# Transposing the attention outputs of a hybrid encoder block while they are loaded, instead of on TensorE

### What is the reference?

```python
def neighborhood_attention(q, k, v, rpb, meta_bias):
    ...
    return jnp.concatenate([out_m, out_g], axis=1).reshape(B, L, H * hd)

def mixer_layer(x, norm_g, w_in, w_pool, pool_scale, rpb, meta_bias, w_out):
    h = rms_norm(x, norm_g)
    proj = h @ w_in                                                     # (B, L, D_IN)
    ...
    u, g_pool, q, k, v, g_na = jnp.split(proj, splits, axis=-1)
    pool_out = pool_mixer(u, w_pool, pool_scale) * jax.nn.silu(g_pool)
    na_out = neighborhood_attention(q.reshape(shp), k.reshape(shp), v.reshape(shp),
                                    rpb, meta_bias) * jax.nn.silu(g_na)
    return x + jnp.concatenate([pool_out, na_out], axis=-1) @ w_out

def encode(x, ...):
    ...
    return rms_norm(h, final_g)[:, N_META:]
```

### Which lines change?

The load of a chunk's attention outputs becomes eight loads, one for each block of 128 channels, each of 512 tokens x 128 channels and with the DMA's transpose, all issued on SyncE (for chunk 0 too, whose other loads stay on GpSimd). The buffers `AB0` and `AB1` keep their places and sizes; their shape is now channels x block x tokens. The 32 products with the identity of a chunk are gone, and VectorE's product with the gate reads its first factor from `AB` in SBUF (bf16) and not from PSUM.

```diff
--- before.py
+++ after.py
@@ -286,10 +286,10 @@
         third += [('Y0', [128, D], F32, at('KR0')), ('Y1', [128, D], F32, at('KR0', 4096))]
         third += [('O0', [128, D], F32, at('VP0_0')), ('O1', [128, D], F32, at('VP0_2'))]
         third += [('UW0_4', [128, D], BF16, at('HTm')), ('junk3', [128, D], BF16, at('PM0'))]
-        third += [('AB1', [128, 4, D], BF16, at('QT0'))]
+        third += [('AB1', H1, BF16, at('QT0'))]
         third += [('UW1_%d' % k, [128, D], BF16, at('QT1', 2048 * k)) for k in range(5)]
         third += [('UW0_%d' % k, [128, D], BF16, at('QT2', 2048 * k)) for k in range(4)]
-        third += [('MIX', [128, 16, 512], BF16, at('PT0')), ('AB0', [128, 4, D], BF16, at('KR2'))]
+        third += [('MIX', [128, 16, 512], BF16, at('PT0')), ('AB0', H1, BF16, at('KR2'))]
         third.sort(key=lambda v: v[3])
         with ExitStack() as es:
             alloc(es, third, 0, 3)
@@ -340,9 +340,11 @@
                             out=UW[cs][k][0:avail, :], in_=u_d[r0:r0 + avail, :]),
                              reads=[('u_d', tt) for tt in range(r0 // 128, (r0 + avail - 1) // 128 + 1)],
                              writes=[('UW', cs, k), ('UW', cs, k, 'a')], dma=('UW', cs, k))
-                S.op(q, lambda e, cs=cs, t0=t0, nt=nt: e.dma_start(
-                    out=AB[cs][:, 0:nt, :], in_=at_d[t0 * 128:(t0 + nt) * 128, :].rearrange('(a p) f -> p a f', p=128)),
-                     reads=[('at_d', q, s_) for q in ((ci, ci + 1) if ci < 4 else (ci + 1, ci + 2)) for s_ in range(4)], writes=[('AB', cs)], dma=('AB', cs))
+                for fc in range(KC):
+                    S.op('sync', lambda e, fc=fc: e.dma_start(
+                        out=AB[cs][:, fc, :], in_=at_d[t0 * 128:t0 * 128 + 512, fc * 128:fc * 128 + 128], transpose=True),
+                         reads=[('at_d', q_, s_) for q_ in ((ci, ci + 1) if ci < 4 else (ci + 1, ci + 2)) for s_ in range(4)],
+                         writes=[('AB', cs, fc)], dma=('AB', cs, fc))
 
             def p3_pooled(ci, cc, pb):
                 s0, sn, t0, nt = p3chunks[ci]
@@ -395,13 +397,6 @@
                         S.op('tensor', lambda e, pg=pg, fc=fc, kc=kc, cs=cs, N=N: e.matmul(
                             banks[pg][:, 0:N], Wg[4 + fc // 2][:, kc, fc % 2 * 128:fc % 2 * 128 + 128], HT3[cs][:, kc, 0:N],
                             start=(kc == 0), stop=(kc == KC - 1)), reads=[('HT3_', cs), ('Wg', 4 + fc // 2)], writes=[PS(pg)])
-                    pa = nextbank()
-                    pab = banks[pa]
-                    for j in range(nt):
-                        S.op('tensor', lambda e, pab=pab, j=j, fc=fc, cs=cs: e.matmul(
-                            pab[:, j * 128:(j + 1) * 128], AB[cs][:, j, fc * 128:(fc + 1) * 128], ident[:],
-                            start=True, stop=True),
-                             reads=[('AB', cs), 'ident'], writes=[PS(pa)])
                     ts = st3['tcount'] % 2; st3['tcount'] += 1
                     S.op('scalar', lambda e, ts=ts, pg=pg, N=N: e.activation(out=TH[ts][:, 0:N], in_=banks[pg][:, 0:N],
                                                                             func=AF.Tanh, scale=0.5),
@@ -409,9 +404,9 @@
                     S.op('vector', lambda e, ts=ts, pg=pg, N=N: e.scalar_tensor_tensor(
                         out=SG[ts][:, 0:N], in0=TH[ts][:, 0:N], scalar=1.0, in1=banks[pg][:, 0:N],
                         op0=ALU.add, op1=ALU.mult), reads=[('TH', ts), PS(pg)], writes=[('SG', ts)])
-                    S.op('vector', lambda e, ts=ts, pab=pab, fc=fc, N=N: e.tensor_tensor(
-                        out=MIX[:, 8 + fc, 0:N], in0=pab[:, 0:N], in1=SG[ts][:, 0:N], op=ALU.mult),
-                         reads=[('SG', ts), PS(pa)], writes=[('MIX', 8 + fc)])
+                    S.op('vector', lambda e, ts=ts, fc=fc, N=N: e.tensor_tensor(
+                        out=MIX[:, 8 + fc, 0:N], in0=AB[cs][:, fc, :], in1=SG[ts][:, 0:N], op=ALU.mult),
+                         reads=[('SG', ts), ('AB', cs, fc)], writes=[('MIX', 8 + fc)])
             def p3_out(ci):
                 s0, sn, t0, nt = p3chunks[ci]
                 for j in range(nt):
```

### What does the profiler show before the change?

One profiled execution on the slowest core, in us unless ns is written; L12 is line 12 of the kernel. 1 busy time (PEld: TensorE's weight loads), 2 busy tenths in 40 slices (PEclk: granted clock), 3 DMA queues, 4 the chain that ended last, 5 costly groups with the idle time before them and its releaser, 6 DMA issues.

```text
span 1799.1 us, 39823 instructions; the slowest of 8 cores (1787.5 to 1799.1 us)
## 1 busy us (share of the span) xinstructions
PE 1711.1 (95%) x14216; PEld 891.3 (50%) x14216; DVE 998.5 (55%) x1893; ACT 823.5 (46%) x1231; POOL 107.7 (6%) x185
## 2 busy tenths in 40 slices
PE   4799999999999999998999999999999999999998
PEld 1344544444455554554555555444444444444443
DVE  2354534442465675665677775555665566546654
ACT  2346676331366764676666772332332233332332
POOL 1011021111000000000000010000000000000000
PEclk9899999999999999999999999999999999999999
DMA  9579788654545575576534457443144313441321
GB/s 264 199 222 282 230 238 247 196 160 153 161 124 154 147 201 143 143 182 163 128 115 125 149 159 252 170 170 121 58 162 170 146 56 139 170 158 65 118 94 59
DMA packets 111303, 287.64 MB, mean 160 GB/s; under 512 B 11203, under 2 KB 33219, under 8 KB 102535
## 3 DMA queue, kind: packets, MB, share of 16 engines
q1 hardware_dynamic: 66743, 169.45, 29.1%
q0 software_dynamic: 35152, 92.51, 18.4%
q10 hardware_dynamic: 9216, 23.14, 4.4%
HBM read 205.91 MB, written 100.90 MB: 171 GB/s over the span
## 4 chain that ended last, share of the span: by engine, by line
PE 85%; DMA 5%; ACT 3%; issue 3%; DVE 2%; SPq 1%; ACTq 0%; DVEq 0%; POOL 0%; POOLq 0%
PE bankpair L426 18%; PE bankpair L577 9%; PE bankpair L368 9%; PE bankpair L395 9%; PE bankpair L864 9%; PE bankpair L609 9%; PE bankpair L883 7%; PE bankpair L989 4%; PE bankpair L958 4%; DMA u_s<-sb_Us 2%; ACT sb_PT L964 2%; PE bankpair L556 1%; PE bankpair L977 1%; PE bankpair L356 1%; PE bankpair L401 1%
## 5 line engine op out<-in xcount | busy, mean ns | idle before, releaser
L964 ACT ACTIVATE sb_PT<-bankpair 128x1024 bf16<-128x1024 f32 (+1 forms) x368 | 318.6, 922 | 168.8 <-PE bankpair L958 83.1
L426 PE MATMUL bankpair<-sb_Wo,sb_MIX 128*128 128x512 bf16 x1536 | 333.5, 379 | 0.0
L970 DVE TENSOR_TENSOR sb_PT<-sb_PT,sb_FT 128x1024 bf16<-128x1024 bf16 (+1 forms) x264 | 175.2, 667 | 119.3 <-ACT sb_PT L964 117.7
L426 PEld LDWEIGHTS bankpair<-sb_Wo,sb_MIX 128*128 128x128 bf16 x1536 | 149.8, 98 | 178.4
L883 PE MATMUL bankpair<-sb_Wz,sb_HT 128*128 128x512 bf16 x768 | 201.8, 386 | 12.7 <-ACT sb_Us L215 10.7
L577 PE MATMUL bankpair<-sb_HT,sb_Wk 128*128 128x512 bf16 (+1 forms) x832 | 192.1, 386 | 8.0 <-DVE sb_Wk L213 4.3
L864 PE MATMUL bankpair<-sb_HT,sb_Wq 128*128 128x512 bf16 x768 | 191.7, 380 | 0.2
L609 PE MATMUL bankpair<-sb_Wv,sb_HT 128*128 128x512 bf16 x816 | 184.0, 379 | 0.0
L368 PE MATMUL bankpair<-sb_HT,sb_Wg 128*128 128x512 bf16 x768 | 182.6, 381 | 0.0
L395 PE MATMUL bankpair<-sb_HT,sb_Wg 128*128 128x512 bf16 x768 | 181.4, 379 | 0.0
L432 ACT ACTIVATE sb_junk<-sb_Y 128x1024 bf16<-128x1024 f32 x48 | 50.7, 1056 | 265.4 <-DVE sb_Y L429 265.4
(11 more groups left out here) (100 smaller groups left out, 1767.4 us busy)
## 6 DMA issues: line engine op xcount, KB each, us to landing
sb_X<-xall SPq DMA_DIRECT2D x51, 512.0 KB, 6.2
sb_XR<-xall SPq DMA_DIRECT2D x48, 512.0 KB, 6.0
y<-sb_O POOLq DMA_DIRECT2D x48, 512.0 KB, 5.2
sb_HT<-hT_s SPq DMA_DIRECT2D x23, 1024.0 KB, 8.5
sb_KR<-kT_s SPq DMA_DIRECT2D x14, 1024.0 KB, 8.0
sb_UW<-u_s SPq DMA_DIRECT2D x54, 256.0 KB, 10.0
kT_s<-sb_KTs POOLq DMA_DIRECT2D x13, 1024.0 KB, 8.5
v_s<-sb_Vs POOLq DMA_DIRECT2D x49, 260.0 KB, 3.5
```

The source lines that it names most:

```text
L426: S.op('tensor', lambda e, po=po, kc=kc, cg=cg, j=j: e.matmul(banks[po][:, :], MIX[:, kc, j * 128:(j + 1) * 128], Wo[kc // 4][:, kc % 4, c ...
L964: S.op('scalar', lambda e: e.activation(out=PT[ps][0:nk, bi, :, 0:n].rearrange('p (a b) q -> p a b q', a=2), in_=bank2[sp][0:nk, :].rearra ...
L970: S.op('vector', lambda e: e.tensor_tensor(out=PT[ps][0:nk, bi, :, 0:n], in0=PT[ps][0:nk, bi, :, 0:n], in1=bl['E'](hs), op=ALU.mult), read ...
```

### What were the times without the change?

| | |
|---|---|
| time, three runs | 1802.81, 1808.1 and 2061.82 us; median 1808.1 us |
| the profiled execution | 1800.71 us, span of its slowest core 1799.1 us |
| spans of the eight cores | 1787.5 to 1799.1 us, granted clock 0.987 to 0.991 |
| busy over the span | TensorE 1711.1 us (95%), its weight loads 891.3, VectorE 998.5, ScalarE 823.5, GpSimd 107.7 |
| 1105 to 1799 us (694.00 us) | TensorE busy 685.69 us, VectorE 390.20, ScalarE 206.31; granted clock 1.00; DMA engines busy 0.35, 126 GB/s |
| chain of waits, whole span | TensorE 85%, DMA 5%, ScalarE 3%, VectorE 2% |

### What was expected?

The prediction took TensorE to bound the last stage (busy 685.69 of 694.00 us). Its terms summed as 1808 - 21 + 5 = 1792 us, with a range of 1780 to 1855 us.

### What happened to the run time?

Run time went down by 0.59%.

The change takes 0.9941 of the time before (95% interval 0.9918 to 0.9965): 1791.31 and 1795.09 us, against 1799.51, 1802.81 and 1808.1 us. Two more of its runs (1896.75 and 2071.27 us), like the one of 2061.82 us before, had the cores of one die at a lower clock and are left out of the ratio. So it is faster by 0.6%, some 10 us, well within 2%.

A forecast was written before the change was run, and what follows sets the result against it.

The forecast's parts named there:

- What the products were worth: Last stage, TensorE's stream: removing 96 groups of four identity products at 0.22 us each saves 21 us.
- VectorE's cheaper operand: Last stage: VectorE reads bf16 from SBUF instead of PSUM; its work is in TensorE's shadow, worth nothing.
- The transposing loads hide: Last stage, SyncE's queue: a chunk's eight pieces could take 41 us and still hide in its 58.7 us.
- The loss at the start: Start of last stage: chunk 0's load, moved into SyncE's queue ahead of the last attention stores, costs an estimated 5 us.
- The way to the other side: Last stage: pieces at 8.1 us each make eleven chunks transfer-bound, adding about 200 us, near 1990 us; over 2% slower: 0.24.

### Why was the prediction right, and which term was off?

**The main cause.** The change is 0.6% faster because it takes 21.0 us of products with the identity out of TensorE's stream in the last stage, and gives 9.2 us of that back at the end of the attention, where chunk 0's eight transposing loads hold up the attention's last stores and, as the order of events has it, TensorE's instructions. With chunk 0 alone put back on the plain load and the identity, all but 0.5 us of the loss vanished and the kernel took 0.9905 of the time before; with plain loads throughout and the transposition left out, it took 0.9891.

**What the products were worth: right.** The forecast was 96 groups of four products at 0.22 us, 21 us, read from the distance of two neighbouring groups in the timeline and not from the group's busy time. By the last stage's length, in the mean of the cores, it was 714.9 - 693.9 = 21.0 us. The groups' busy time, 37.1 us for 384 products in the profile before, would have promised 2%.

**VectorE's cheaper operand: right that it is worth nothing.** It is not even cheaper: 692 ns from PSUM in float, 693 ns from SBUF in bf16, beside a second operand in float.

**The transposing loads hide: right in the steady state.** The forecast allowed eight of them up to 41 us in a chunk of 58.7. They took SyncE 13.0 to 17.5 us a chunk and landed 7.2 us after their issue in the median, and the last stage was as long with them as with plain loads (693.9 against 694.1 us). They are not free on the DMA engines: from 1195 to 1652 us, where SyncE's queue moved 44.2 MB either way, its packets took 39.3% of the engines' time, against 28.5% with plain loads in the place of all transposing ones: 49 us over eight chunks, or 6.2 us more a chunk. The Trainium skill, "Advanced Engine Details and Errata", section "X-Bar Transpose (TRN2)", says that transposing DMAs are as fast as regular ones on trn2; for these 128 KB blocks the trace doesn't agree, with those 6.2 us more for each 1 MB, and with 1484 ns of issue for one against 371 ns for a plain load of eight times its bytes.

**The loss at the start: the right place, half the size.** This is the term of the sum that was mis-sized: "I take off 5 us, an estimate", for chunk 0's loads moved ahead of the last attention stores in SyncE's queue, with no chunk before them to hide in. It was 9.2 us. The estimate was worked out from no row, and named the stores alone. The trace shows their delay (VectorE waits 7.4 to 10.4 us for a free buffer on the eight cores), of which 3.9 us in the mean reach TensorE, and two things beside it. First, TensorE stands another 2.9 us for nothing that the profile shows; its own instructions come in through the same DMA engines, and these waits end just after a late packet of them. Second, its clock is granted at its lower level after the idle stretch: on the slowest core 0.57 over 1080 to 1100 us against 0.91 before. The late instructions came out most clearly when the last stores were issued by ScalarE: the wait for a store was gone, but TensorE stood 3.9 to 8.6 us, until 1.3 to 2.0 us after 16 KB of instructions had arrived, and 7.9 of the 9.2 us stayed. The Trainium skill, "DMA: Bandwidth & Descriptors", section "Issuing engines are not separate DMA queues", says that DMAs from whichever engine share the same 16 DMA engines, and that another issuer saves only the time of issuing; that run agrees, with 1.3 us saved.

**The time itself: partly luck.** The forecast of 1792 us lies close to the measured 1791.31 and 1795.09. But the sum started from 1808 us, and the three runs of the kernel before on which the ratio rests have a mean of 1803.5; from there the same terms give 1787.5 us, 5.7 below the mean of the two measured. That is about the 4.2 us by which the loss was taken too small, and 1.6 us more (in the mean of the cores) ahead of the end of the attention, where the program is unchanged. The base was 4.5 us too high, the loss 4.2 us too small, and the two made up for each other.

**The way to the other side: did not come.** It had the chunks bound by their transfers, with 8.1 us for each piece, one after another; a piece took 1.5 us of issue, and the eight overlapped in landing. A weaker form of it was seen when chunk 0's loads were moved behind the last stores: sixteen transposing loads in a row delayed the residual tiles behind them by 12.3 to 15.9 us.

**What stays open.** That the late instructions cost TensorE the time is read from the order of events on the eight cores; no run changed the instruction loads alone. Of the change's own 9.2 us TensorE's waits account for 6.8 (3.9 for VectorE, 2.9 for nothing that the profile shows); that the other 2.4 are the lower clock is a guess, and no run kept the clock up. With chunk 0's eight pieces loaded plain, in the same place, 3.6 us were left, so 5.6 us go with the transpose, by its issue and its packets together.

### What carries over to other kernels?

Price what leaves a matmul stream by the distance between its neighbours in the timeline, not by the busy time of the group. When one big load becomes several small ones in an in-order queue, look at what stands behind the first set, where nothing hides it: here 88 loads cost nothing in eleven chunks, and the first chunk's 8 cost 9 us. The best kernel of these that computes the same left that first chunk as it was (0.9905 of the time before). A store that frees a buffer should not stand behind a burst of loads that nobody needs yet; and moving the store to another queue helped little here (1.3 of 9.2 us), as the burst stayed on the same DMA engines. Moving the burst behind the stores helped little in sum either (0.9922 against 0.9941): it then stood, with the next chunk's, ahead of the residual tiles, and the last stage grew by 7.2 us.

### What did the runs show of the hardware?

- A transposing load of 512 x 128 bf16 holds the issuing queue for 1142 to 5026 ns, 1484 in the median; the same block without the transpose takes 505 ns in the median, and a plain load of 1 MB 371 ns.
- TensorE's instructions arrive as DMA packets of 16 KB (three fewer with 768 instructions gone). In the attention's tail, with its many small products, they follow each other in some 4 to 10 us; with eight transposing loads in flight, and the stores on another queue, a gap of 12 to 17 us was seen, and TensorE stood still until after the packet had ended.
- VectorE's product of 128 x 512 with one float operand took the same 0.69 us whether the other was float in PSUM or bf16 in SBUF.
